# Gather rings of four and four slots instead of eight and eight, with all sixteen query tiles kept in SBUF

### What does this kernel compute?

```python
def peer_ffn(x, w_q, sub_keys, peer_u, peer_v):        # x is h1, one row for each token
    q = (xt @ w_q).reshape(T, PEER_HEADS, 2, HALF)     # 8 heads, 2 halves of 128: 16 tiles of w_q
    sc = jnp.einsum('thpd,hpnd->thpn', q, sub_keys)    # 128 keys for each half
    s_top, i_top = lax.top_k(sc, PEER_TOPK)            # 16 best of each half
    ...
    best, pos = lax.top_k(cand, PEER_TOPK)             # 16 best of the 256 pairs
    idx = jnp.take_along_axis(cidx, pos, axis=-1)      # 8 * 16 = 128 experts for each token
    gate = jax.nn.softmax(best, axis=-1)
    def block(args):                                   # 128 tokens at a time
        hu = jnp.einsum('tkd,td->tk', peer_u[ic], xc)
        act = jax.nn.gelu(hu, approximate=False) * gc
        return jnp.einsum('tk,tkd->td', act, peer_v[ic])
```

### What was edited?

`RING` goes from 8 to 4, so that `u` and `v` have four slots each in the tile `rings`, which keeps its size of sixteen. The other eight slots hold query tiles 8 to 15, so `NW` is now 16 and no tile of `w_q` is loaded after the first block. Row numbers now run on over all turns (`row % RING` is the slot, `row // RING` the count of its landings), and the gathers of GpSimd are written through `next_u` and `next_v`. A `u` row is issued four steps ahead of its use, not eight, and so is a `v` row. The second eight query tiles are loaded once, after the first block's norm has been reached, because the tile serves the projection earlier.

```diff
-RING = 8
+RING = 4
+ROOM, HELD_Q = 16, 8
...
-        NW = 8
+        NW = HELD_Q + ROOM - 2 * RING
...
+        more_q = t.rings[:, 2 * RING:ROOM, :].rearrange("p s (k c) -> p s k c", k=KT)
...
-        w_q, q = sb("wq_ring", [P, NW, KT, P]), sb("q_T", [P, 2, P])
+        held_q, q = sb("wq_ring", [P, HELD_Q, KT, P]), sb("q_T", [P, 2, P])
+
+        def w_q(slot):
+            return held_q[:, slot, :, :] if slot < HELD_Q else more_q[:, slot - HELD_Q, :, :]
...
-            FIRST, LATER = range(NW), range(NW, HP)
+            FIRST, MORE, LATER = range(HELD_Q), range(HELD_Q, NW), range(NW, HP)
             load_wq(0, FIRST)
...
+            load_wq(0, MORE)
             load_block(1)
             load_wq(0, LATER)
...
+            def next_u(row):
+
+                after = row + RING
+                if after % TOPK == 0 and after < PAIRS_LEFT:
+                    pool.wait_ge(picked, after // TOPK + 1)
+                elif after == PAIRS_LEFT:
+                    pool.wait_ge(samp_idx_loaded, 32)
+                pool.wait_ge(dots, row + 1)
+                pool.sem_inc(waited_pool, 1)
+                gather(pool, u[:, after % RING, :], d["peer_u"][0], index_of(after)).then_inc(u_landed[after % RING], 16)
+
+            def next_v(row):
+
+                after = row + RING
...
+                if row >= 0:
+                    pool.wait_ge(v_used, RING + row + 1)
+                    pool.sem_inc(waited_pool, 1)
+                gather(pool, v[:, after % RING, :], d["peer_v"][0], index_of(after)).then_inc(v_landed[after % RING], 16)
+
             def a_turn(turn, n, nb, sums=True, dots_left=True, new_block=None, old_block=None):
 
-                last = n == H - 1 and ending(turn)
-                for s in range(TOPK):
...
+                for s in range(TOPK if dots_left else TOPK + EACH - RING):
+                    row = turn * TOPK + s
+                    if row + RING < PAIRS_LEFT + EACH:
+                        next_u(row)
+                    if row - TOPK + RING >= 0:
+                        next_v(row - TOPK)
...
-        t.rings = sb("rings", [P, 2 * RING, D])
+        t.rings = sb("rings", [P, ROOM, D])
```

More of the change, by code:

```diff
@@ L832, in steady_phase @@
         samp_state, samp_term = per_head(w_o[0:BH, 0:KT // 2, :]), per_head(w_o[0:BH, KT // 2:, :])
-        samp_room = w_q[:, NW - 1]
+        samp_room = held_q[:, HELD_Q - 1]
         samp_rows, samp_vecs, samp_sa = samp_room[0:R, 0:2, :], per_head(samp_room[0:BH, 2:5, :]), samp_room[0:BH, 5, 0:HD]
@@ L838, in steady_phase @@
         EACH = SLOTS // PER
-        assert EACH == RING
+        PAIRS_LEFT = TBLOCKS * SLOTS
         samp_top = flat(ops[:, 0]).rearrange("p (j h a k) -> p j h a k", j=2, h=H, a=2)
@@ L1045, in load_wq @@
                     slot = wq_slot[nb, j]
-                    sp.dma_start(w_q[:, slot, :, :], d["wq_tiles"][half_head(nb, j)]).then_inc(wq_loaded[slot], 16)
+                    sp.dma_start(w_q(slot), d["wq_tiles"][half_head(nb, j)]).then_inc(wq_loaded[slot], 16)
             def load_h(nb):
@@ L1235, in _ @@
                 gather(pool, u[:, s, :], d["peer_u"][0], idx[:, 0, s:s + 1]).then_inc(u_landed[s], 16)
-            def a_turn(turn, n, nb, sums=True, dots_left=True, new_block=None, old_block=None):
-                last = n == H - 1 and ending(turn)
-                for s in range(TOPK):
[L1241 to L1259, removed]
@@ new lines, in index_of @@
+            def index_of(row):
+                if row >= PAIRS_LEFT:
+                    return samp_idx[:, row - PAIRS_LEFT:row - PAIRS_LEFT + 1]
+                return idx[:, row // TOPK % 4, row % TOPK:row % TOPK + 1]
+            def next_u(row):
[7 more added lines that the diff above has]
+                gather(pool, u[:, after % RING, :], d["peer_u"][0], index_of(after)).then_inc(u_landed[after % RING], 16)
@@ new lines, in next_v @@
+            def next_v(row):
+                after = row + RING
+                if after == 0:
+                    for stored in t.conv_stored:
+                        pool.wait_ge(stored, 16 * 6)
+                if row >= 0:
+                    pool.wait_ge(v_used, RING + row + 1)
+                    pool.sem_inc(waited_pool, 1)
+                gather(pool, v[:, after % RING, :], d["peer_v"][0], index_of(after)).then_inc(v_landed[after % RING], 16)
+            def a_turn(turn, n, nb, sums=True, dots_left=True, new_block=None, old_block=None):
+                for s in range(TOPK if dots_left else TOPK + EACH - RING):
[4 more added lines that the diff above has]
+                        next_v(row - TOPK)
@@ L1353, in query @@
                 for kt in range(KT):
-                    last = pe.matmul(bank[2 + j % 2][:, 0:rows], w_q[:, wq_slot[nb, j], kt, :], h1T[:, kt, 0:rows],
+                    last = pe.matmul(bank[2 + j % 2][:, 0:rows], w_q(wq_slot[nb, j])[:, kt, :], h1T[:, kt, 0:rows],
                                      start=(kt == 0), stop=(kt == KT - 1))
@@ L1412, in a_turn @@
                                 pe.wait_ge(samp_copied, 3)
-                        pe.wait_ge(v_landed[s % RING], (turn * 2 + s // RING - 1) * 16)
+                        row = (turn - 1) * TOPK + s
+                        pe.wait_ge(v_landed[row % RING], (row // RING + 1) * 16)
                         pe.wait_ge(diag_ready, (turn - 1) * TOPK + s + 1)
                         for half in range(2):
-                            mm = pe.matmul(out_ps[:, half, :], diag[:, s % DIAGS, :], v[:, s % RING, half * 512:(half + 1) * 512],
+                            mm = pe.matmul(out_ps[:, half, :], diag[:, s % DIAGS, :], v[:, row % RING, half * 512:(half + 1) * 512],
                                            start=head == 0 and s == 0, stop=head == H - 1 and s == TOPK - 1)
@@ L1432, in a_turn @@
                     for e in range(EACH):
-                        pe.wait_ge(v_landed[e], (turn * 2 + 1) * 16)
+                        row = PAIRS_LEFT + e
+                        pe.wait_ge(v_landed[row % RING], (row // RING + 1) * 16)
                         pe.wait_ge(diag_ready, turn * TOPK + e + 1)
                         for half in range(2):
-                            mm = pe.matmul(wide_ps[0:NS, half, :], diag[:, e % DIAGS, 0:NS], v[:, e, half * 512:(half + 1) * 512],
+                            mm = pe.matmul(wide_ps[0:NS, half, :], diag[:, e % DIAGS, 0:NS], v[:, row % RING, half * 512:(half + 1) * 512],
                                            start=e == 0, stop=e == EACH - 1)
@@ L1778, in a_turn @@
                     for e in range(EACH):
-                        dve.wait_ge(u_landed[e], (turn * 2 + 1) * 16)
-                        dve.tensor_tensor_reduce(u[:, e, :], u[:, e, :], x_samp, 1.0, 0.0, ALU.mult, ALU.add,
+                        row = PAIRS_LEFT + e
+                        dve.wait_ge(u_landed[row % RING], (row // RING + 1) * 16)
+                        dve.tensor_tensor_reduce(u[:, row % RING, :], u[:, row % RING, :], x_samp, 1.0, 0.0, ALU.mult, ALU.add,
                                                  samp_hu[:, e:e + 1]).then_inc(dots, 1)
@@ L1790, in a_turn @@
                 for s in range(TOPK):
-                    dve.wait_ge(u_landed[s % RING], (turn * 2 + s // RING + 1) * 16)
-                    dve.tensor_tensor_reduce(u[:, s % RING, :], u[:, s % RING, :], x, 1.0, 0.0, ALU.mult, ALU.add,
+                    row = turn * TOPK + s
+                    dve.wait_ge(u_landed[row % RING], (row // RING + 1) * 16)
+                    dve.tensor_tensor_reduce(u[:, row % RING, :], u[:, row % RING, :], x, 1.0, 0.0, ALU.mult, ALU.add,
                                              hu[:, par, s:s + 1]).then_inc(dots, 1)
```

### Where does the old version spend its time?

The page is one execution under the profiler, slowest core; times in us unless marked ns, Lnnn a source line. Parts: engine busy times, 40 slices in busy tenths (PEclk is TensorE's granted clock), DMA queues, the critical chain, the costliest instruction groups (busy, mean ns, idle before and its releaser), DMA issues.

```text
span 3515.7 us, 52988 instructions
## 1 busy us (share of the span) xinstructions
PE 3209.2 (91%) x17651; PEld 1701.2 (48%) x17651; DVE 2404.9 (68%) x5831; ACT 854.6 (24%) x2031; POOL 2119.0 (60%) x2229
## 2 busy tenths in 40 slices
PE   4998998599999999999999999999999999989977
PEld 2665655454544454445444545454445444534422
DVE  5564324767766776677767767776777677878785
ACT  2322111123222222222222222322232223222221
POOL 0011900466767666776676667666776676776665
PEclk9999999899999999999999999999999999999999
DMA  4345131799999999999999999999999999999998
GB/s 160 104 120 150 45 126 63 258 361 388 408 409 408 403 409 404 398 398 409 405 400 396 408 400 395 398 409 406 394 397 408 407 395 388 408 408 397 393 382 300
DMA packets 386397, 1205.49 MB, mean 343 GB/s; under 512 B 49810, under 2 KB 97302, under 8 KB 386000
## 3 DMA queue, kind: packets, MB, share of 16 engines
q0 software_dynamic: 302112, 1099.09, 80.0%
q1 hardware_dynamic: 82288, 100.85, 8.5%
q10 hardware_dynamic: 1728, 2.16, 0.2%
HBM read 1178.45 MB, written 31.94 MB: 344 GB/s over the span
## 4 chain that ended last, share of the span: by engine, by line
PE 51%; DMA 16%; DVE 10%; issue 7%; POOL 5%; SPq 0%; ACT 0%; DVEq 0%; POOLq 0%; ACTq 0%
PE ep_ps L1416 33%; DMA rings<-in_peer_v_dram,idx 12%; PE front_ps L1285 8%; PE front_ps L1336 4%; DMA rings<-in_peer_u_dram,idx 3%; DVE rings L1792 3%; PE front_ps L1354 2%; POOL rings L733 2%; PE ep_ps L321 2%; POOL w_o L1206 2%; POOL w_o L1213 1%; PE front_ps L1345 0%; DVE top_places L1703 0%; DVE top_places L1706 0%; DVE others L1704 0%
## 5 line engine op out<-in xcount | busy, mean ns | idle before, releaser
L1416 PE MATMUL ep_ps<-rings,diag 128*128 128x512 f32 x4096 | 1997.6, 615 | 149.8 <-DMA rings<-in_peer_v_dram,idx 127.8
L733 POOL DMA_INDIRECT rings<-in_peer_u_dram,idx x1024 | 980.1, 957 | 674.7 <-issue 398.6
L1792 DVE CUSTOM_DVE_ANT_0 rings<-rings,x_ps 128x1024 f32<-128x1024 f32 x1024 | 1238.5, 1212 | 82.7 <-DMA rings<-in_peer_u_dram,idx 79.3
L733 POOL DMA_INDIRECT rings<-in_peer_v_dram,idx x1024 | 991.4, 968 | 375.2 <-issue 266.7
L1416 PEld LDWEIGHTS ep_ps<-rings,diag 128*128 128x128 f32 x4096 | 719.6, 192 | 924.2 <-issue 603.5
L1532 ACT ACTIVATE diag<-ident,act_v 128x128 f32<-128x128 f32 x1024 | 378.9, 393 | 551.1 <-PE ep_ps L1416 548.3
L1354 PEld LDWEIGHTS front_ps<-h1T,wq_ring 128*128 128x128 f32 x2304 | 287.5, 197 | 63.6 <-issue 63.6
L1354 PE MATMUL front_ps<-h1T,wq_ring 128*128 128x128 f32 (+1 forms) x2304 | 287.4, 278 | 1.2 <-issue 1.2
L491 PE MATMUL job_ps<-rings,w_ring 128*128 128x352 f32 (+2 forms) x672 | 208.9, 474 | 7.8 <-ACTq L535 3.9
L1512 ACT ACTIVATE q_T<-front_ps 128x128 f32<-128x128 f32 (+1 forms) x144 | 38.3, 266 | 702.4 <-PE front_ps L1354 702.4
L321 PE MATMUL ep_ps<-rings 128*128 128x352 f32 x576 | 199.0, 481 | 2.9 <-DMA rings<-in_w_in_dram 2.9
(11 more groups left out here) (348 smaller groups left out, 2958.1 us busy)
## 6 DMA issues: line engine op xcount, KB each, us to landing
wq_ring<-scratch_wq_tiles SPq DMA_DIRECT2D x80, 512.0 KB, 6.8
rings<-in_peer_u_dram,idx POOLq DMA_INDIRECT x1024, 15.1
rings<-in_peer_v_dram,idx POOLq DMA_INDIRECT x1024, 15.0
ops<-scratch_op_blocks SPq DMA_DIRECT2D x35, 256.0 KB
scratch_wq_tiles<-in_w_q_dram SPq DMA_DIRECT2D x16, 512.0 KB, 5.1
w_ring<-in_w_in_dram SPq DMA_DIRECT2D x12, 512.0 KB, 3.9
rings<-in_w_in_dram SPq DMA_DIRECT2D x12, 512.0 KB, 7.8
xrow<-in_x_prompt_dram SPq DMA_DIRECT2D x8, 512.0 KB, 3.6
```

The lines of the kernel that those rows point to most:

```text
L733: return pool.indirect_dma_start(out=ring, out_offset=None, in_=table, in_offset=bass.IndirectOffsetOnAxis(ap=index, axis=0))
L1416: mm = pe.matmul(out_ps[:, half, :], diag[:, s % DIAGS, :], v[:, s % RING, half * 512:(half + 1) * 512], start=head == 0 and s == 0, stop= ...
L1792: dve.tensor_tensor_reduce(u[:, s % RING, :], u[:, s % RING, :], x, 1.0, 0.0, ALU.mult, ALU.add, hu[:, par, s:s + 1]).then_inc(dots, 1)
```

### How long did it take before?

| quantity | value |
|---|---|
| time, median of three | 3518.61 us |
| span of the profiled execution | 3515.7 us |
| TensorE busy | 3209.2 us (91%) |
| VectorE busy | 2404.9 us (68%) |
| GpSimd busy | 2119.0 us (60%) |
| ScalarE busy | 854.6 us (24%) |
| moved by DMA | 1205.49 MB, mean 343 GB/s |
| of it by the gathers' queue | 1099.09 MB |
| mean granted TensorE clock | 0.978 of full speed |

### Faster or slower?

The kernel now needs 2.8% more time.

The changed kernel takes 3614.29 us (median of four, 3611.27 to 3628.71) against 3519.12 us for the kernel before in the same session (3518.39 to 3521.03). The ratio is 1.0281, 95% interval 1.0268 to 1.0293: 95 us slower.

The account below looks back on a forecast made before the run. The prediction took transfers to bound the kernel from the ninth slice on, GpSimd close behind. 3518.6 - 82 (dropped query tile loads) + 135 (gaps from short rings) = 3572 us; it predicted 3570 us, range 3450 to 3700.

Parts of the forecast that it names:

- The kernel is bound by the transfers where the change acts: From the ninth slice on, DMA engines nine tenths busy at 388 to 409 GB/s set the time, GpSimd close behind.
- 64 loads of 1.28 us of all engines are worth 82 us: Saturated stretch: 64 of 80 query tile loads go, 524 KB each at 408 GB/s; gain 82 us, 1.3 us a turn.
- A slot that comes round in 10.7 us has only 2.8 us left after transfer, use and issue: Four-slot rings: 4.1 us transfer, 1.3 us VectorE, 2.5 us GpSimd leave 2.8 us for queueing and irregularities.
- The light-load transfer of 4.1 us: A gather from issue to landing where load is light, against 15.1 us now; the least transfer share of a slot's 10.7 us.
- The loss is 135 us: Short rings: one or two DMA gaps in each of 64 turns, 2.1 us a turn together, 135 us lost.
- the wait of 4.6 us: GpSimd waits for a dot as long as 4.6 us, 247 times in 2500 us; a four-slot backlog is shorter than that.
- DMA goes idle in the gaps: During GpSimd's waits for a dot, the four-slot backlog runs out and DMA idles; today 15 us of backlog feeds it.
- GpSimd, which issues hardly faster than the transfers run, cannot rebuild the backlog: After a gap, GpSimd's gathers, 0.96 us each plus idle and two a step, cannot refill the transfer queue.
- The other side: Rival: five or six gathers in flight keep DMA full, nearly all 82 us return, about 3445 us; chance of faster 0.27.

### Why was the prediction right, and where it was off?

The prediction was 3570 us and slower; 3614.3 us was measured against 3519.1 for the kernel before, inside the range of 3450 to 3700. The main cause of the 95 us is the short rings: a slot has to come round in 11 us and no longer in 22, so lateness anywhere on its way delays the next gather and the rate falls from 401 to 379 GB/s. With rings of four and four and the query tiles still loaded again, the kernel took 3682.4 us against 3515.9, 166 us more; not loading the tiles again gives 68 us of that back.

*The kernel is bound by the transfers where the change acts: right.* Without any reload and with rings of eight the kernel took 3434.6 us against 3515.9, at the same 401 GB/s. With long rings the bytes set the time. (The 388 to 409 GB/s that the prediction gives from the ninth slice on are those of slices ten to 38; the ninth has 361 and the last two 382 and 300.)

*64 loads of 1.28 us of all engines are worth 82 us: right for long rings, too high for short ones.* With rings of eight, leaving out every reload gave 81 us; 64 of the 72 loads dropped there lie in the long stretch, which makes 1.27 us each. With rings of four the 64 loads gave 68 us, 1.06 us each. There the transfers run at 379 to 381 GB/s and not at 401, so a load finds part of its room in the dips. That reading is argued, and no run isolates it.

*A slot that comes round in 10.7 us has only 2.8 us left after transfer, use and issue: right in kind, and it is the mechanism; the sum has a slip.* The 4.1 us of transfer run from the start of GpSimd's instruction and so hold 0.94 us of issue, which the 2.5 us of GpSimd hold again: 3.7 us were left. On the other side, for the way from the end of a use to the next gather the sum has only the 0.30 us of idle that stand before any gather, and that way took at least 0.8 us. In the changed kernel the loop of a slot is four steps of 2.83 us, 11.3 us: 9.2 to 9.5 us from the gather's start to the end of the use, and 1.8 to 2.2 us until the next gather. With the increment of a semaphore on which nobody waits taken out between GpSimd's wait and its gather, up to 0.5 us off the way from signal to gather, the kernel took 3556.6 us, 58 us less, and the same edit in rings of eight gave 3517.2 us against 3517.5, nothing. With rings of six and six, and twelve query tiles on chip, the kernel took 3492.2 us, which puts the loss from shorter rings at an estimated 9 to 16 us.

The light-load transfer of 4.1 us in that sum is one gather, from the start of GpSimd's instruction to the landing. The Trainium skill, "DMA: Bandwidth & Descriptors", section "Anatomy of one DMA — SWDGE (gpsimd) path", gives a transfer about 2.0 us fixed, setup and completion together, and its bytes at 436 GB/s on top, which by its figures would be an estimated 3.2 us for 524 KB. The trace is 0.9 us above that, about as much as the 0.94 us that GpSimd spends on issuing a gather.

*The loss is 135 us, 2.1 us in each of 64 turns of 16 steps, from one or two waits of GpSimd for a dot (VectorE's use of a u row) in which the backlog runs dry: too small, and read from one side.* This is the term that was mis-sized; 166 us were measured, 2.6 us a turn. The estimate was not worked out from rows: the wait of 4.6 us that it leans on is the longest of 247 with a mean of 0.74 us, so that it came this near is partly luck. The prediction worked out the loop of a u slot and took the irregularity from VectorE. But a short u ring beside a long v ring (3557.0 us) costs an estimated 75 to 82 us, and a short v ring beside a long u ring (3642.3 us) 160 to 167 us, about all that both short rings cost. The v loop, through TensorE and second in GpSimd's order, was the tight one. Issuing v before u was by itself worth 58 us (3556.6 us), although it made u slots wait longer. Why the v loop is the tighter one is only partly shown. The order is a part of it. TensorE's small slack was a theory that did not hold by itself, since half the matmul work on v rows gave just 33 us (3581.0 us), at a mean granted clock that fell from 0.98 to 0.89 and blurs the run.

*DMA goes idle in the gaps: right in effect, but as dips and not as stops.* The share of the transfer engines reads 0.99 in the changed kernel against 1.02. The rate falls from 401 to 379 GB/s; it is under 300 GB/s in 7.2% of the microseconds against 1.0% before, but under 200 GB/s in only 0.9%.

*GpSimd, which issues hardly faster than the transfers run, cannot rebuild the backlog: not shown.* Its pace of 1.25 us a gather is the same in the kernel without the increments, which won 58 us, and the idle before an unblocked gather stayed at 0.30 us. What counted there was the latency from signal to gather. No run made GpSimd issue faster.

*The other side, five or six gathers in flight keep the engines full, about 3445 us: did not happen as the change stands, but was nearer than it looked.* Without the increments and with v issued first, rings of four and four with all sixteen tiles on chip took 3504.5 us, below the 3517.5 us of the kernel before. The rate was then 392 GB/s, still short of the 401 with sixteen slots.

### What carries over to other kernels?

A ring's length is not the number of buffers but the time a slot has to come round, slots times step. Compare it with issue, transfer, use and turnaround together, on both sides if two rings share an issuer, before giving slots away; here 16 us for six slots cost 9 to 16 us and 11 us for four cost 166 us. Before giving away half of the slots, measure a step between: six and six with twelve tiles (3492.2 us) beat both eight and eight with eight and four and four with sixteen. Where a ring is short, look first at the instructions between the signal and the next issue and at the order of issue. With four slots each of the two was worth 58 us, with six both together 10 us, and with eight the instruction was worth nothing (the order was not tried there).

### What did the hardware show that was not expected?

- A semaphore increment between a wait and a gather on GpSimd costs about 0.5 us of latency from signal to gather (minimum 0.8 us with it, 0.3 us without), and none of it shows in the gap between two gathers that do not wait, which is 0.30 us in both.
- The share of the transfer engines hardly tells that they deliver less. It read 0.99 at 379 GB/s and 1.02 at 401 GB/s; packets that take 200 to 2000 ns count as busy.
- Less matmul work lowered TensorE's clock: with the matmuls on v rows halved, the mean granted clock from 900 to 3400 us was 0.89 of full speed against 0.99, the engine being busy 74% against 92% of that stretch in the changed kernel. The clock is on record only at full and at half speed (2.4 and 1.2 GHz), so that mean is about 22% of the stretch at half speed, against 1%.
